# Twelve weight slots instead of ten, eight consecutive rows to a partition, and alternate column groups for the two halves of the array

**Trace summary.** One profiled execution on the slowest core, in us unless ns is written; L12 is line 12 of the kernel. 1 busy time (PEld: TensorE's weight loads), 2 busy tenths in 40 slices (PEclk: granted clock), 3 DMA queues, 4 the chain that ended last, 5 costly groups with the idle time before them and its releaser, 6 DMA issues.

```text
span 1199.2 us, 13847 instructions
## 1 busy us (share of the span) xinstructions
PE 1123.9 (94%) x5307; PEld 521.2 (43%) x5307; DVE 326.8 (27%) x785; ACT 181.7 (15%) x352; POOL 31.3 (3%) x41
## 2 busy tenths in 40 slices
PE   6999999999999999999999999999999999999986
PEld 5888887853433333333333333333333333333332
DVE  2899973424111111111111111111111111111111
ACT  2111365222110101011000001100000000000012
POOL 2340000000000000000000000000000000000000
PEclk9999999999999999999999999999999999999999
DMA  9955433549999999999999999999999999999995
GB/s 290 347 179 173 141 104 146 193 171 369 417 428 428 427 427 428 427 428 428 428 428 428 428 428 428 428 428 428 428 428 428 428 428 428 428 428 428 428 428 212
DMA packets 60919, 441.72 MB, mean 368 GB/s; under 512 B 4023, under 2 KB 33977, under 8 KB 36184
## 3 DMA queue, kind: packets, MB, share of 16 engines
q1 hardware_dynamic: 59920, 439.37, 89.1%
q0 software_dynamic: 624, 1.60, 0.5%
q10 hardware_dynamic: 344, 0.30, 0.1%
HBM read 440.08 MB, written 1.05 MB: 368 GB/s over the span
## 4 chain that ended last, share of the span: by engine, by line
PE 57%; DMA 41%; ACT 1%; DVE 1%; issue 0%; SPq 0%; ACTq 0%
DMA arena<-in_w_down 40%; PE bank L1287 27%; PE bank L1074 17%; PE bank L1274 3%; PE bank L1184 2%; PE bank L1259 2%; PE bank L1324 1%; DMA arena<-in_x 1%; PE bank L1266 1%; PE bank L1331 1%; PE bank L1292 1%; PE bank L1097 1%; PE bank L1123 0%; PE bank L1112 0%; PE bank L1301 0%
## 5 line engine op out<-in xcount | busy, mean ns | idle before, releaser
L1287 PE MATMUL bank<-arena 128*64 128x512 f32 x3072 | 693.0, 595 | 51.8 <-DMA arena<-in_w_up 28.2
L1287 PEld LDWEIGHTS bank<-arena 128*64 128x64 f32 x3072 | 218.5, 137 | 478.4 <-issue 393.9
L1074 PE MATMUL bank<-arena 128*128 128x256 f32 x800 | 176.3, 383 | 0.1
L1074 PEld LDWEIGHTS bank<-arena 128*128 128x128 f32 x800 | 153.1, 192 | 21.5 <-issue 0.7
L732 DVE SCALAR_TENSOR_TENSOR conv_out<-arena,conv_out x240 | 97.1, 483 | 0.2
L957 DVE TENSOR_SCALAR bias_selector<-ones_bf,expert_onehot 96x64 bf16<-96x64 bf16 x32 | 7.6, 237 | 281.6 <-PE bank L1266 281.6
L971 DVE TENSOR_SCALAR conv_out<-bank 128x512 f32<-128x512 f32 x32 | 22.1, 691 | 208.5 <-PE bank L1287 208.5
L975 DVE TENSOR_SCALAR conv_out<-bank 128x512 f32<-128x512 f32 x32 | 22.1, 692 | 197.2 <-PE bank L1287 197.2
L1274 PE MATMUL bank<-arena,conv_out 64*128 64x512 f32 x256 | 63.6, 615 | 0.7 <-ACT arena L617 0.7
L1259 PE MATMUL bank<-x_normed,conv_out 128*64 128x512 f32 x256 | 60.5, 593 | 0.0
L613 ACT ACTIVATE arena<-bank 128x512 f32<-128x512 f32 x32 | 19.1, 597 | 267.8 <-PE bank L1259 267.8
(11 more groups left out here) (181 smaller groups left out, 477.3 us busy)
## 6 DMA issues: line engine op xcount, KB each, us to landing
arena<-in_w_gate SPq DMA_DIRECT2D x64, 2048.0 KB, 45.0
arena<-in_w_up SPq DMA_DIRECT2D x64, 2048.0 KB, 44.9
arena<-in_w_down SPq DMA_DIRECT2D x63, 2048.0 KB, 43.1
arena<-in_w_in SPq DMA_DIRECT2D x21, 1024.0 KB, 11.9
arena<-in_w_conv_out SPq DMA_DIRECT2D x4, 1024.0 KB, 5.2
arena<-in_w_attn_out SPq DMA_DIRECT2D x4, 1024.0 KB, 5.0
arena<-in_w_out SPq DMA_DIRECT2D x4, 1024.0 KB, 4.8
arena<-in_w_down SPq DMA_DIRECT2D x2, 1024.0 KB, 43.4
```

The costliest lines, as they stand in the source:

```text
L1074: last = pe.matmul(bank[n % 3][:, j * T:(j + 1) * T], w[:, c, j * P:(j + 1) * P], src[:, c, :], start=(c == 0), stop=(c == C - 1))
L1287: last = pe.matmul(dst[h * CAP:(h + 1) * CAP, :], lhs(EROWS * i + k), w[:, k, h * 512:(h + 1) * 512], start=(i == 0 and k == 0), stop=(i = ...
```

**Timings so far.**

| | before |
|---|---|
| median of 3 runs (lowest to highest) | 1202.32 us (1202.01 to 1202.64) |
| the profiled execution: time, span | 1201.08 us, 1199.2 us |
| TensorE busy | 1123.9 us (94%) |
| VectorE, ScalarE busy | 326.8 us (27%), 181.7 us (15%) |
| DMA over the span | 441.72 MB, 368 GB/s |
| chain that ended last | TensorE 57%, DMA 41% |
| expert loads | 2048 KB each, about 43 to 45 us from issue to landing |

**Reference program.**

```python
h = rms_norm(x, g_mix)
z = h @ w_in + b_in
...
x = x + (gate_conv * y_conv + gate_attn * y_attn) @ w_out
...
# mixture of experts, for each block of tokens xblk of an expert e
g = xblk @ w_gate[e] + b_gate[e]
u = xblk @ w_up[e] + b_up[e]
g = jnp.minimum(g, SWIGLU_LIMIT)
u = jnp.clip(u, -SWIGLU_LIMIT, SWIGLU_LIMIT)
a = (u + 1.0) * (g * jax.nn.sigmoid(SWIGLU_ALPHA * g))
y = a @ w_down[e] + b_down[e]          # weighted and added to the tokens
...
return rms_norm(x, g_final)
```

**Change tried.** SBUF is laid out anew. Conv output, keys, values, the normed columns and small tables move into the arena or share buffers, and the arena is exactly six places for a whole matrix (twelve slots of 2 MiB). A matrix now has eight consecutive rows (32 KB) to a partition. The first twelve matrices and the last four come in parts by rows, each with its own wait; the others in one transfer of 4 MiB. Output column 8p + 4h + k of gate and up goes to half h of the array: the moving operand and the bias are read in groups of four columns, alternately for the two halves. In the last two rounds the order on TensorE is changed, the down product of expert 30 goes to another bank, and the final norm multiplies by the gain and the norm in one step. The router's weights are loaded from ScalarE's queue, `b_down` and `g_final` at other times.

```diff
-MSLOTS = 10
-CYCLE = 5
...
+MROWS = EW * EROWS
+MATRIX = EW * EPIECE
...
+NM = 3 * NE
+PAIRS = 6
...
+WHOLES = range(3 * PAIRS, NM - 4)
+ROW_PARTS = {n: [(0, 4), (4, 8)] for n in range(3)}
+ROW_PARTS[3] = [(0, 4), (4, 6), (6, 8)]
+ROW_PARTS[4] = [(4, 8), (0, 2), (2, 4)]
+ROW_PARTS[5] = [(0, 2), (2, 4), (4, 6), (6, 8)]
+ROW_PARTS[6] = [(0, 1), (1, 2), (2, 4), (4, 6), (6, 8)]
+for _n in range(7, 2 * PAIRS):
+    ROW_PARTS[_n] = [(0, 2), (2, 4), (4, 6), (6, 8)]
+ROW_PARTS[NM - 1] = [(0, 4), (4, 6), (6, 8)]
...
+def parts_of(n):
+    return ROW_PARTS.get(n, [(0, MROWS)] if n in WHOLES else [(0, EROWS), (EROWS, MROWS)])
...
+        pairs = [part(off, MATRIX) for off in (HT0, 0, ATTN0_, 4 * PIECE, 8 * PIECE, GATES0_)]
...
-                w = t_in[("w_gate", "w_up", "w_down")[j // EW]].rearrange("e (i p k) n -> e i p (k n)", p=P, k=EROWS)
...
+                rows = t_in[("w_gate", "w_up", "w_down")[j]].rearrange("e (p k) n -> e p k n", k=MROWS)
...
+            first_rows(0, 0, silu_ready, 2)
+            first_rows(0, 4, s_masked, 4)
+            first_rows(4, 4, piece_done, CONV0 + 2)
+            first_rows(1, 0, piece_done, CONV0 + 4)
             sp.wait_ge(pt_done, 12)
...
+            first_rows(2, 0, pv_done, 4)
+            first_rows(1, 4, piece_done, ATTN0 + 2)
+            first_rows(3, 0, piece_done, ATTN0 + NO)
+            first_rows(2, 4, piece_done, ATTN0 + NO)
+            first_rows(5, 0, mixed_ready, NO)
+            first_rows(3, 4, piece_done, WOUT0 + 1)
+            first_rows(3, 6, piece_done, WOUT0 + 2)
+            first_rows(4, 0, piece_done, WOUT0 + 3)
+            first_rows(4, 2, piece_done, FRONT)
+            first_rows(5, 2, piece_done, FRONT)
+            first_rows(5, 4, parts_done, TT)
             sp.wait_ge(xh_ready, 2 * TT)
...
+            first_rows(5, 6, x_added, 1)
+            for n in range(PAIRS, WHOLES[0]):
+                for lo, hi in parts_of(n):
+                    refill(n, lo, hi)
+            with sp.Fori(LOOP0, (WHOLES[-1] + 1) // PAIRS) as cycle:
+                for i in range(PAIRS):
+                    b, j = divmod(i + 1, 3)
+                    sp.wait_ge(piece_done, cycle * (PAIRS * EW) + (FRONT + EW * (i - PAIRS) + EW))
+                    load(i, 0, MROWS, rows_full[i, 0], cycle * ROUNDS + (b if j < 2 else b - 1), j)
...
+            def by_half(flat, h):
+
+
+                return flat.rearrange("q (p h k) -> q h p k", h=2, k=EROWS)[:, h]
+
+            def product(dst, n, lhs, bias=None, cycle=None, halves=(0, 1)):
+
+                rows = matrix_rows(n)
+                cols = by_half if bias is not None else in_half
+                for i in halves:
                     for k in range(EROWS):
...
+                        row = EROWS * i + k
+                        row_arrived(n, row, cycle)
                         for h in range(2):
...
+                            last = pe.matmul(dst[h * CAP:(h + 1) * CAP, :], lhs(row), cols(rows[:, row, :], h),
+                                             start=(row == 0), stop=(row == MROWS - 1))
...
+            b = NE - 1
+            pe.wait_ge(actT_out, b)
+            gate_product(b, NM - 4)
+            pe.wait_ge(swT_out, b)
+            up_product(NM - 3)
+            down_product(b - 1, NM - 2, dst=G, halves=(0,))
+            turn_act(b)
+            turn_weights(b)
+            down_product(b - 1, NM - 2, dst=G, halves=(1,))
+            pe.wait_ge(yb_out, b)
+            scatter((0,), swT_late, y_late)
+            down_product(b, NM - 1, columns=act_late)
+            scatter((1,), swT_late, y_late)
```

More of the change, by code:

```diff
@@ L29 @@
 SLOTS = 12
+SHIFT = 1
 PIECE = 2048
@@ L52, with matrix_source, rows_used, landed @@
 EW = D // (P * EROWS)
+MROWS = EW * EROWS
+MATRIX = EW * EPIECE
 MPE = 3 * EW
-MSLOTS = 10
-CYCLE = 5
-assert CYCLE * MPE % MSLOTS == 0
-LEAD = MPE - 2 * EW
[L64 to L74, removed]
+NM = 3 * NE
+PAIRS = 6
+FURTHER_PAIRS = (0, 3, 4)
+LOOP0 = 3
+ROUNDS = PAIRS // 3
+LEAD = MPE - 2 * EW
+def matrix_source(n):
+    if n < 2:
+        return 0, n
+    if n == NM - 1:
+        return NE - 1, 2
+    b, j = divmod(n + 1, 3)
+    return (b, j) if j < 2 else (b - 1, j)
+WHOLES = range(3 * PAIRS, NM - 4)
[7 more added lines that the diff above has]
+ROW_PARTS[NM - 1] = [(0, 4), (4, 6), (6, 8)]
+ROWS_USED = {n: (0, 1, 5) if n == 0 else (1, 5) for n in range(PAIRS)}
+def rows_used(n, row):
+    return sum(len(ROWS_USED[k]) for k in range(n)) + ROWS_USED[n].index(row) + 1
+def parts_of(n):
+    return ROW_PARTS.get(n, [(0, MROWS)] if n in WHOLES else [(0, EROWS), (EROWS, MROWS)])
+def landed(n, lo):
+    return 16 * sum(1 for k in range(n % PAIRS, n + 1, PAIRS) for first, _ in parts_of(k) if first == lo)
 VEC = {}
@@ L104, in build @@
         U_LEN, ATTN_LEN = C * (KTAPS - 1 + T), 9 * 4 * P
-        X0 = SLOTS * PIECE
-        HT0 = X0 + 2 * PIECE
+        HT0 = SLOTS * PIECE
         U0 = HT0 + PIECE
-        ATTN0_ = U0 + U_LEN
-        QT0 = ATTN0_ + ATTN_LEN
+        FREE0 = U0 + U_LEN
+        ATTN0_ = HT0 + MATRIX
+        KPAD0 = ATTN0_ + ATTN_LEN
+        V0 = KPAD0 + 4 * T
+        QT0 = V0 + 2 * T
         GATES0_ = QT0 + PIECE
-        arena = sb("arena", [P, GATES0_ + 2 * PIECE])
+        CV0 = GATES0_ + 2 * PIECE
+        X0 = CV0 + PIECE
+        arena = sb("arena", [P, X0 + PIECE])
+        assert X0 + PIECE == PAIRS * MATRIX and QT0 + PIECE == ATTN0_ + MATRIX // 2 + EPIECE
         def part(off, *dims):
@@ L126, in build @@
         xh = sb("x_normed", [P, TT, D])
[L127 to L130, removed]
+        cv = part(CV0, C, T)
+        kpad = part(KPAD0, 4, T)
+        vT = part(V0, T)
+        v = part(V0 + T, TT, P)
         attn = part(ATTN0_, ATTN_LEN)
@@ L136, in build @@
         cw = attn[:, P:P + C * KTAPS].rearrange("p (c k) -> p c k", c=C)
[L137 to L141, removed]
+        glu_work = part(FREE0, 4 * T)
+        sigb = glu_work.rearrange("p (a b t) -> p a b t", a=2, b=2)
+        geights = sb("g_ffn_by_eights", [P, C])
+        rows_d = sb("conv_w_rows_then_biases", [P, D])
         cwrows = rows_d[0:KTAPS, :]
-        bias_h = rows_d[:].bitcast(bf16)
+        bias_h = rows_d[0:PARTS * NE, :].bitcast(bf16)
         ident = sb("ident", [P, P])
-        ident4 = sb("four_idents", [P, NE])
-        ones = sb("ones", [P, P])
+        ones = part(FREE0 + 4 * T, P)
         ones_h = sb("ones_bf16", [P, P], bf16)
         before = sb("strictly_before", [P, P], bf16)
-        ndist = sb("minus_distance", [P, 2 * P])
+        ndist = part(FREE0 + 4 * T + P, 2 * P)
         iota = sb("slot_iota", [P, 2, CAP])
         sinks = sb("sinks", [P, NH])
-        brt = sb("b_router", [P, NE])
-        wrt = sb("w_router", [P, C, NE])
+        xT, actT = sb("x_columns", [P, 4, 2, CAP])[:], sb("act_columns", [P, 4, 2, CAP])[:]
+        yb, xg = sb("y_block", [P, 512])[:], sb("x_block", [P, 512])[:]
+        gmin, hidden = sb("gate_clipped", [P, 512])[:], sb("hidden", [P, 512])[:]
+        sel, selw = sb("select", [P, TT, CAP])[:], sb("select_weighted", [P, TT, 2 * CAP])[:]
+        swT = sb("scatter", [P, TT, P])[:]
         eps = sb("eps", [P, 1])
@@ L179, in over @@
         def over(t, off, *dims):
-            flat = t[:].rearrange("p a b -> p (a b)") if len(t.shape) == 3 else t[:]
+            flat = t[:]
+            if len(t.shape) == 3:
+                flat = flat.rearrange("p a b -> p (a b)")
+            if len(t.shape) == 4:
+                flat = flat.rearrange("p a b c -> p (a b c)")
             n = 1
@@ L196, in build @@
         hfT = cv
[L197 to L205, removed]
@@ L207, in build @@
-        xT, actT = over(gates, PIECE, 4, 2, CAP), over(gates, PIECE + 512, 4, 2, CAP)
-        yb, xg = over(gates, PIECE + 1024, 512), over(gates, PIECE + 1536, 512)
+        logit_parts = over(actT, 0, TT, P)
+        rt = over(hidden, 0, 6 * TT, NE).rearrange("p (k t) e -> p k t e", k=6)
+        logits, member = over(hidden, 384, TT, NE), over(hidden, 448, TT, NE)
+        cnt = over(gmin, 256, NE)
+        flag = sb("flags", [P, PASSES - 1, NE])
+        wT = yb[PARTS * NE:P, 0:T]
         sig = xg
-        gmin, hidden = over(cv, 0, 512), over(cv, 512, 512)
@@ L211, in build @@
         uclip = hidden
[L212 to L215, removed]
+        y_late, swT_late, act_late = xg, part(0, TT, P), xT
+        bdown = rows_d[PARTS * NE:P, :]
         bgate, bup = bias_h[:, 0:D], bias_h[:, D:2 * D]
         bias_rest = over(xh, 0, 2 * D)[0:PARTS * NE, :]
-        gfin = glu_work
+        gfin = part(ATTN0_, D)
         ysum = xh
-        tab = over(gates, 0, EXTRA, (PASSES - 1) * NE)
@@ L222, in build @@
[L222 to L225, removed]
+        tab = part(HT0, EXTRA, (PASSES - 1) * NE)
+        tab2 = part(HT0 + 1536, EXTRA, (PASSES - 1) * NE)
+        FURTHER0 = HT0 + 3072
+        rel = part(FURTHER0, PASSES - 1, NE)
+        pos, blockno, eids, zero96, enum = (part(FURTHER0 + 96, 96), part(FURTHER0 + 192, EXTRA),
```

(230 more changed lines are left out.)

101 lines of the change are left out of this document (34 added, 67 removed).

**Forecast.** Beyond the first experts the stream of expert weights was taken as the bound; 13 to 14 us from more weights landed early plus 2 to 3 us at the end made 16 us less: 1186 us, between 1179 and 1193.

**Outcome.** The edit saved 1.8% of the run time.

| | before | after |
|---|---|---|
| median (lowest to highest), 4 runs each | 1202.16 us (1201.53 to 1202.64) | 1180.96 us (1180.2 to 1181.84) |
| ratio, 95% interval | | 0.9824 [0.9807, 0.9841] |
| span of the profiled execution | 1199.2 us | 1179.1 us |
| TensorE busy | 1123.9 us (94%) | 1119.2 us (95%) |
| DMA over the span | 441.72 MB, 368 GB/s | 441.69 MB, 375 GB/s |

The kernel is 21.2 us faster. It moves nearly the same bytes and does nearly the same work on TensorE, in less time.

A forecast was written before the change was run, and what follows sets the result against it.

The forecast's parts named there:

- the head start: Before the weight stream becomes unbroken: twelve slots leave about three 2.1 MB pieces less to come, 13 to 14 us saved.
- That the stream bounds the kernel: Beyond the first experts: weights of an expert take 29.4 us, a TensorE round 26.3 us, so TensorE waits for loads.
- nearly twelve: Pieces of 2.1 MB that the changed kernel should have landed by 285 us, filling twelve slots in smaller parts.
- its nine for the kernel before: Pieces landed by 285 us in the kernel before: 18.9 MB of 402.7 MB, counted back from the stream's end near 1184.
- The rate: Unbroken weight stream from 330 us on: 428 to 429 GB/s in the kernel before, used to price 2.1 MB at 4.9 us.
- The tail: After the last weights land: some 4 us before, about 2 us with new order and split last matrix; 2 to 3 saved.
- The column groups: Gate and up products: reading in four-column groups should cost little, and a round has 3 us to spare.
- the strongest way to a slower kernel: Gate and up at half speed add 13.7 us a round; TensorE bounds, ending near 1580 us; chance of slower 0.09.

**Why the prediction was right, and which terms were off.**

The main cause of the 21.2 us is the head start, with 10.1 us; the higher rate of the stream brings 5.7 us, and a shorter end most of the rest. The kernel is bound by one stream of 402.7 MB of expert weights that runs without a break from about 290 us, and twelve slots let two more pieces of 2.1 MB land before that. With the loads held to ten slots' worth and all else as changed, the kernel took 1191.1 us instead of 1180.96, 10.1 us more, and the DMA rate between 180 and 285 us fell from 244 back to 201 GB/s.

- That the stream bounds the kernel, so that only its start, its rate and its tail count: right. In the changed kernel too TensorE's idle time in the rounds ends with loads of weights, and its busy time hardly moved (1123.9 to 1119.2 us).
- The size of the head start: the forecast was about three pieces less to come and 13 to 14 us. It was two pieces, 10.1 us. Added up packet by packet, the trace of before has 9.9 pieces in by 285 us and that of after 12.0: both rings were full or nearly so, and the head start was the two added slots. So the forecast's "nearly twelve" held, and its nine for the kernel before was the error. It was counted back from 1184 us at 428.5 GB/s with every byte taken for a weight, while the queue thinned out to 311 and 78 GB/s in its last 4 us and also carried other data.
- The rate: the forecast took the 428.5 GB/s of before for the changed kernel as well. This step failed. The rate from 400 to 1000 us is 432 GB/s, and it comes with moving a whole matrix in one transfer of 4 MiB, 32 KB to a partition: with each of these split in two, it was 428 again and the kernel took 1186.67 us, 5.7 us more. This term was missing; without it the gain would have been 15.5 us. The Trainium skill (DMA: Bandwidth & Descriptors, "Measured (HBM→SBUF, 128 partitions, SWDGE, issued from GpSimd)") shows bandwidth still rising from transfers of 1 MB to one of 16 MB; the trace agrees in direction only, with 428 at 2 MiB and 432 at 4 MiB, from another queue that never ran empty; whether the longer packets or the smaller number of transfers raised it stays open. The same page ("Where 436 GB/s comes from") puts the ceiling of the ports at 435.2 GB/s, under which 432 stays.
- The tail: the forecast was 2 to 3 us from the new order and the split of the last matrix. Before, the last product ended 6.6 us behind the end of the stream, and now it ends 3.7 us behind it: 2.9 us, as forecast. With TensorE's old order put back alone (the down product of expert 30 whole, then the transposes, then its whole scatter, then the last down product) it ended 5.8 us behind it, and the span of the one execution was 2.1 us longer (1181.2 us against 1179.1). So the order is most of this term; the split was not tried by itself.
- The column groups: the forecast was that gate and up, which now read alternate groups of four columns, would cost little more, with half speed as the strongest way to a slower kernel. A product of gate or up takes 594 ns a record, the down product, which reads its columns in one run, 593 ns. Right. The Trainium skill (SBUF — State Buffer, "Door 1: The DMA port swizzle") says that SBUF has lines of 16 bytes and that accesses within a line have full bandwidth, with a price for each that crosses to a new one, and that four float32 fill a line. By that rule, groups of four should read about as fast as one run; the trace agrees, with 594 against 593 ns.
- That the forecast of 1186 us came so near was in part luck: two errors of opposite sign, 3 to 4 us too much for the head start and 5.7 us left out for the rate, partly cancelled. With the loads held to ten slots' worth and the whole matrices split in two, both at once, the kernel took 1196.94 us, 5.1 us under before. Between the profiled executions that rest is 4.2 us: 2.8 us of it is the tail, 0.7 us a stream that still ends sooner, and 0.7 us a shorter way from the last product to the end of the span. The last two terms the forecast did not have, and no run isolated them; the other 0.9 us lies between the medians and the profiled executions.

**What to carry to other kernels.**

Where one stream of loads runs to the end, a further slot is worth the time of the bytes that it lets land before the stream becomes unbroken (here 4.9 us for 2.1 MB), and it is worth that once. Here it could be had because the queues stood half idle in the front part (200 GB/s from 180 to 285 us); later, with ten slots' worth of loads as with twelve, the rate was the same 432 GB/s. Count the head start, the rate and the tail as three separate terms: here they were 10.1, 5.7 and about 3 us, and the first two added up within 0.2 us when taken away together. Do not carry a rate from one kernel into the sum for the next where the form of the transfers changes with it: here that moved it by 4 GB/s and the time by 5.7 us.

**What was not expected of the hardware.**

Transfers of 2 MiB with 16 KB to a partition, queued behind one another without a gap and with a DMA share of 1.01, do not yet move all that the queues can: the same bytes as 4 MiB with 32 KB to a partition moved at 432 GB/s instead of 428 over 600 us, in the kernel with ten slots' worth of loads as in the one with twelve. The longer packets and the smaller number of transfers were not told apart.
